# Second chunk's down products in PSUM banks 0 and 1, and positions shifted for the one-hot

## Chip, cores and metric

One core of one Trainium2 chip. The metric is the device time of one execution in microseconds (us), the median of three runs. The kernel before takes 1719.06 us (1718.17 to 1720.07).

## The reference

A transformer block on 1024 tokens of width 1024 in fp32: layer norm, a mixer (pooling branch and sliding-window attention, gated and merged), layer norm, a mixture of 64 experts with a shared expert, layer norm. The change lies in the experts:

```python
scores = sigmoid(xt @ w_router)                      # 1024 x 64
# 4 of 8 groups kept, then the top 8 experts of each token; gates = sel / sum * 2.5
# every expert e gets the tokens that chose it:
yb = (silu(xb @ w_eg[e]) * (xb @ w_eu[e])) @ w_ed[e] * gate   # 1024 -> 256 -> 1024
acc[tok] += yb
y = acc + shared_expert(xt)
```

How many tokens an expert gets depends on the data. The mean is 128.

## The kernel before

Up to about 760 us the kernel does the mixer, the router and the shared expert. Then a loop goes over the experts, four to a step (`quad`), sorted by their number of tokens in three forms: long (168 slots), middle (148 slots) and short (128 slots). Long and middle experts have two chunks of slots: the first 128 and the rest (40 or 20). In this trace eight experts are long, 28 are middle and 28 are short; after a change of form up to three experts still keep parts of the form before.

Each engine runs its own instruction stream, in order, and semaphores tie them. For expert number j the work is:

- VectorE makes a one-hot matrix (line 1509, `make_onehot`): for every token its position in the expert's list (`posm`) is compared with the slot numbers. Since one expert can be spread over several blocks, a block has a base, and before the comparison line 1670 adds the base (`btab`) to the 256 slot numbers, giving `iotab`.
- TensorE multiplies the one-hot with token numbers and gates (`make_list`, line 918), VectorE turns this into indices (lines 1518 to 1525), GpSimd gathers the token rows (lines 628 and 632).
- TensorE transposes the gathered rows into banks 0 and 1 (line 923; in the long form the second chunk into bank 2, line 927). ScalarE copies banks 0 and 1 to `xgT` (line 1166, semaphore `xgT_taken`). In the middle form VectorE transposes the second chunk itself (line 1675).
- TensorE does the gate and up products into banks 3 and 4 (line 935). ScalarE takes the sigmoid (1194), VectorE makes `h_full` (1678, 1680), ScalarE its high part (1200), VectorE the low part (1684, 1686).
- TensorE does the down products (`down`), one half of the 1024 columns in bank 5 and the other in bank 6. First chunk: 12 matmuls, line 972. Second chunk: 8 matmuls, line 968, in the same two banks. It therefore waits until VectorE (line 1638, bank 5) and ScalarE (line 1180, bank 6) have emptied them (`y_taken`). Then ScalarE copies the second chunk's low rows out (`y_low`, line 1185) and VectorE adds them to the high rows (line 1644).
- ScalarE and VectorE split the next down weights into high and low parts (`wd_hi` line 1205, `wd_lo` line 1690); wd_hi may only be overwritten once the down products of the expert before are done.
- GpSimd scatters the result with an adding DMA (line 653). SyncE loads the weights, 3 MB an expert, in two buffers (lines 518 to 523).

The loop is software-pipelined by a fixed order in the code. In step j TensorE does: list of expert j+1, gate and up products of j, transposes of j+1, down products of j-1 (`behind(down, ...)`). VectorE does in step j: indices of j+1, line 1670 and the one-hot of j+3, line 1675 for j+1, the h products of j, the emptying of the down products of j-1 (`take_y`, lines 1638 and 1644), and wd_lo of j. ScalarE: sigmoid of j, copies of the transposes of j+1, h_hi of j, `take_y` of j-1 (lines 1180 and 1185), wd_hi of j.

Of the kernel before, what the change touches and what calls it, by code (L numbers as in the profile page):

```python
# [61 lines left out]
def build(nc, x, ln0_g, ln0_b, w_in, b_in, w_pool, pool_scale, attn_sinks, w_br_pool, w_br_attn,  # L62
# [15 lines left out]
    with ctx:  # L78
# [100 lines left out]
        block_no = at("block_no", l0 + 13 * KB + 128, [P, 1])  # L179
        iotab = at("iotab", l0 + 14 * KB, [P, WIDE])  # L180
        gidx = [at(f"gidx{j}", l0 + 15 * KB + 64 * j, [P, NC], i32) for j in range(2)]
# [131 lines left out]
        y_ready = sem("y_ready")  # L313
        y_taken = [sem(f"y_taken{h}") for h in range(2)]
        y_low_ready = sem("y_low_ready")
        h_cleared = sem("h_cleared")
# [225 lines left out]
        def _(pool):  # L542
# [103 lines left out]
            def scatter(it, j, slots, slots_before):  # L646

                for h in range(2):
                    wait(pool, y_taken[h], it * 8 + 2 * (j + 1))
                wait_scattered(pool, it, j - 1, slots, slots_before)  # L650
                pool.sem_inc(pool_turn, 1)
                for c, (_, size) in enumerate(chunks_of(slots)):
                    gp.indirect_dma_start(out=acc_dram[:, :],  # L653
                                          out_offset=bass.IndirectOffsetOnAxis(ap=sidx[j][0:size, c:c + 1], axis=0),
                                          in_=ysb[j % 2][0:size, c, :], in_offset=None,
                                          compute_op=ALU.add).then_inc((scattered, scattered_rest)[c][j], 16)
# [39 lines left out]
        def _(pe):  # L696
# [260 lines left out]
            def down(it, j, slots, slots_before):  # L957
# [3 lines left out]
                for c, (s0, size) in enumerate(chunks_of(slots)):  # L961
                    for h in range(2):
                        wait(pe, y_taken[h], it * 8 + 2 * j + c)
                        for f in range(NF):
                            if c:
                                both = low_of(form(j, 3, slots, slots_before)) + size
                                for n, b in enumerate((wd_hi, wd_lo)):
                                    last = mm(bank[5 + h][0:both, :], h_hi[j % 2][:, f, s0:s0 + both], b[:, f, h * HALF:(h + 1) * HALF],  # L968
                                              start=f + n == 0, stop=f == NF - 1 and n == 1)
# [7 lines left out]
            def quad(it, slots, slots_before):  # L977

                for j in range(QUAD):
# [18 lines left out]
                    if rows_of == SLOTS:  # L998
                        wait(pe, gathered_rest[(j + 1) % 2], it * 32 + 16 * ((j + 1) // 2 + 1))
                    transposes((j + 1) % 2, rows_of)  # L1000
                    behind(down, it, j, slots, slots_before)
# [20 lines left out]
        def _(act):  # L1022
# [153 lines left out]
            def take_y(it, j, slots, slots_before):  # L1176
                wait(act, sidx_ready, it * 4 + (j + 1))
                wait_scattered(act, it, j - 2, slots, slots_before)
                wait(act, y_ready, it * 16 + 4 * j + 2)
                A(ysb[j % 2][:, 0, HALF:D], bank[6][:, :], ACT.Copy, scale=sgate[j][:, 0, :]).then_inc(y_taken[1], 1 if slots > SHORT else 2)  # L1180
                if slots > SHORT:
                    low, size = low_of(form(j, 3, slots, slots_before)), slots - SHORT
                    for h in range(2):
                        wait(act, y_ready, it * 16 + 4 * j + 3 + h)
                        A(y_low[0:size, h, :], bank[5 + h][low:low + size, :], ACT.Copy,  # L1185
                          scale=sgate[j][low:low + size, 1, :]).then_inc(y_low_ready, 1)
# [46 lines left out]
        def _(dve):  # L1233
# [270 lines left out]

            def make_onehot(e, slots):

                w = WIDE if slots > SHORT else SHORT
                slot, base = (posm[:, e, :], iotas) if isinstance(e, int) else (posm[:, bass.ds(e, 1), :].rearrange("p o t -> p (o t)"), iotab)
                v.tensor_tensor(onehot[:, :, 0:w], slot.rearrange("p (t o) -> p t o", o=1).to_broadcast([P, NT, w]),  # L1509
                                base[:, 0:w].rearrange("p (o s) -> p o s", o=1).to_broadcast([P, NT, w]),  # L1510
                                ALU.is_equal).then_inc(onehot_ready, 1)
# [15 lines left out]
            for i in range(2):  # L1527
                if i:
                    dve.wait_ge(list_ready, i)
                make_onehot(i, SLOTS)  # L1530
                dve.wait_ge(list_ready, i + 1)
                make_index(i, SLOTS, lambda ins, q: link(ins))
            make_onehot(2, SLOTS)

# [100 lines left out]
            def take_y(it, j, slots, slots_before):  # L1635
                wait_scattered(dve, it, j - 2, slots, slots_before)
                wait(dve, y_ready, it * 16 + 4 * j + 1)
                v.tensor_scalar(ysb[j % 2][:, 0, 0:HALF], bank[5][:, :], sgate[j][:, 0, :], None,  # L1638
                                ALU.mult).then_inc(y_taken[0], 1 if slots > SHORT else 2)
                if slots > SHORT:  # L1640
                    size = slots - SHORT
                    for h in range(2):
                        wait(dve, y_low_ready, it * 8 + 2 * j + h + 1)
                        v.scalar_tensor_tensor(ysb[j % 2][0:size, 1, h * HALF:(h + 1) * HALF], bank[5 + h][0:size, :], sgate[j][0:size, 1, :],  # L1644
                                               y_low[0:size, h, :], ALU.mult, ALU.add).then_inc(y_taken[h], 1)

            def quad(it, slots, slots_before):

                for j in range(QUAD):
# [19 lines left out]
                    e3 = j + 3 if known else dve.value_load(etab[0:1, at3], min_val=0, max_val=NE - 1)  # L1669
                    chain(v.tensor_scalar(iotab[:, :], (iotas_m if slots == MIDDLE else iotas)[:, :], btab[:, at3], None, ALU.add), 6)  # L1670
                    make_onehot(e3, slots)
                    if form(j, 2, slots, slots_before) == MIDDLE:
# [87 lines left out]
```

## Time and profile before

| | before |
|---|---|
| median of 3 runs | 1719.06 us (1718.17 to 1720.07) |
| the profiled execution | 1715.72 us |
| its span | 1713.9 us |
| TensorE busy | 1517.8 us (89%) |
| VectorE busy | 953.4 us (56%) |
| ScalarE busy | 563.5 us (33%) |
| GpSimd busy | 470.9 us (27%) |
| mean granted TensorE clock | 0.958 of 2.4 GHz |

The durations of the trace are those of one execution, whose own time is 1715.72 us. Matmuls are pipelined: the end of each is modelled, so that its duration is longer than the distance to the start of the next. In the timelines a row gives the start, the duration, the engine, the line, the operation with its tiles and shapes, and in brackets the idle time ahead of it with the instruction that ended it. "PEclk" is the granted share of TensorE's full clock.

### The profile page before, as it was taken

What the parts mean: (1) busy time and instruction counts of PE and PEld (TensorE: products, weight loads), DVE (VectorE), ACT (ScalarE), POOL (GpSimd) and SP (SyncE); (2) the same over time, 40 slices, a digit from 0 to 9 for tenths busy, and PEclk for the clock granted to TensorE, in tenths of its full rate; (3) what the DMA queues carried; (4) which work ended last, traced back from release to release, by engine and by line L of the source; (5) the groups of instructions that cost most, each with busy time, mean ns of one, the idle gap of its engine ahead of it and who ended that gap; (6) DMA issues with size and microseconds to landing.
All of it is one profiled execution on the core that took longest, in us unless ns stands there. A gap on an engine that the chain in (4) does not pass through costs nothing.

```text
span 1713.9 us, 27103 instructions
## 1 busy us (share of the span) xinstructions
PE 1517.8 (89%) x9566; PEld 1297.9 (76%) x9567; DVE 953.4 (56%) x1853; ACT 563.5 (33%) x910; POOL 470.9 (27%) x303
## 2 busy tenths in 40 slices
PE   4999579999999698789999989999999999999960
PEld 3786447888887576578888877877788899999960
DVE  6322782112226945875556666666666666666646
ACT  4323772111114022103233343334333334433332
POOL 0030000000002847023334444444444322222214
PEclk9999789999999899989999999999999999999985
DMA  4111001111115122457798888888889999999964
GB/s 154 37 50 49 1 1 33 45 47 49 49 50 197 35 95 82 172 175 254 230 277 261 284 297 277 273 284 293 283 266 290 308 380 378 374 373 368 377 185 196
DMA packets 111421, 335.37 MB, mean 196 GB/s; under 512 B 11649, under 2 KB 51103, under 8 KB 94967
## 3 DMA queue, kind: packets, MB, share of 16 engines
q1 hardware_dynamic: 88471, 257.31, 39.7%
q0 software_dynamic: 22880, 77.12, 18.6%
q8 instruction: 45, 0.74, 0.2%
q14 instruction: 25, 0.20, 0.0%
HBM read 283.27 MB, written 51.12 MB: 195 GB/s over the span
## 4 chain that ended last, share of the span: by engine, by line
PE 57%; DVE 17%; issue 12%; ACT 7%; DMA 5%; DVEq 1%; ACTq 0%; SPq 0%; POOLq 0%
PE bank L719 24%; PE bank L935 15%; PE bank L835 5%; PE bank L968 4%; DMA W<-in_w_exp_up_dram 4%; ACT wd_hi L1205 3%; PE bank L972 3%; DVE ysb L1638 2%; PE bank L923 1%; DVE xgT L1675 1%; DVE small L1330 1%; PE bank L763 1%; ACT h_hi L1200 1%; DVE S_sb L1327 1%; PE bank L918 1%
## 5 line engine op out<-in xcount | busy, mean ns | idle before, releaser
L935 PE MATMUL bank<-xgT,W 128*128 128x148 f32 (+2 forms) x4096 | 518.5, 288 | 3.6 <-DMA W<-in_w_exp_up_dram 1.5
L935 PEld LDWEIGHTS bank<-xgT,W 128*128 128x128 f32 x4096 | 506.5, 192 | 5.0 <-issue 3.4
L719 PE MATMUL bank<-XT,u_hi 128*128 128x512 f32 x992 | 307.7, 392 | 3.4 <-DVE XT L1407 1.8
L653 POOL DMA_INDIRECT acc_rows<-ysb,sidx x100 | 174.9, 1749 | 411.5 <-DVE ysb L1644 244.0
L719 PEld LDWEIGHTS bank<-XT,u_hi 128*128 128x128 f32 x992 | 186.6, 189 | 43.6 <-issue 3.4
L1690 DVE TENSOR_TENSOR wd_lo<-W,wd_hi 128x2048 fp32r<-128x2048 f32 x64 | 146.7, 2292 | 110.1 <-ACT wd_hi L1205 110.1
L719 PE MATMUL bank<-XT,u_lo 128*128 128x512 f32 x496 | 193.7, 391 | 0.0
L1265 DVE TENSOR_TENSOR u_lo<-u_raw,u_hi 128x1024 fp32r<-128x1024 f32 x45 | 61.6, 1376 | 236.4 <-ACT u_hi L1034 236.4
L1194 ACT ACTIVATE sig<-bank 128x296 f32<-128x296 f32 (+2 forms) x64 | 26.0, 407 | 389.7 <-PE bank L935 389.7
L632 POOL DMA_INDIRECT xg<-x_rows,gidx x77 | 96.5, 1253 | 208.1 <-DVE gidx L1525 200.2
L584 POOL TENSOR_TENSOR xh<-xh,g1b 128x1024 f32<-128x1024 f32 x8 | 22.6, 2823 | 416.9 <-DVE xh L1390 416.9
L1205 ACT ACTIVATE wd_hi<-W 128x2048 fp32r<-128x2048 f32 x64 | 122.0, 1906 | 0.9
L1509 DVE TENSOR_TENSOR onehot<-posm,iotab 128x2048 bf16<-128x2048 f32 (+1 forms) x63 | 114.5, 1818 | 9.4 <-DVE iotab L1670 0.2
L972 PE MATMUL bank<-wd_hi,h_hi 128*128 128x512 f32 x256 | 107.1, 418 | 5.0 <-DVE wd_lo L1690 5.0
L719 PEld LDWEIGHTS bank<-XT,u_lo 128*128 128x128 f32 x496 | 93.5, 189 | 19.6
L972 PE MATMUL bank<-wd_hi,h_lo 128*128 128x512 f32 x256 | 101.1, 395 | 0.0
L972 PE MATMUL bank<-wd_lo,h_hi 128*128 128x512 f32 x256 | 100.7, 393 | 0.0
L1166 ACT ACTIVATE xgT<-bank 128x512 f32<-128x512 f32 x130 | 70.6, 596 | 78.2 <-PE bank L927 52.4
L1644 DVE SCALAR_TENSOR_TENSOR ysb<-bank,sgate,y_low 20x512 f32<-20x512 f32 (+1 forms) x72 | 53.2, 740 | 76.6 <-ACT y_low L1185 76.6
L968 PE MATMUL bank<-wd_hi,h_hi 128*52 128x512 f32 (+2 forms) x144 | 58.5, 406 | 33.3 <-DVE ysb L1638 33.0
L1109 ACT ACTIVATE gate_sb<-bank,cols 128x512 f32<-128x512 f32 x32 | 22.1, 690 | 190.9 <-PE bank L719 190.9
L1185 ACT ACTIVATE y_low<-bank,sgate 20x512 f32<-20x512 f32 (+1 forms) x72 | 49.0, 681 | 57.9 <-PE bank L968 57.9
(291 smaller groups left out, 2212.5 us busy)
## 6 DMA issues: line engine op xcount, KB each, us to landing
W<-in_w_exp_gate_dram SPq DMA_DIRECT2D x64, 1024.0 KB, 8.8
W<-in_w_exp_up_dram SPq DMA_DIRECT2D x64, 1024.0 KB, 11.0
W<-in_w_exp_down_dram SPq DMA_DIRECT2D x64, 1024.0 KB, 8.8
u_raw<-in_w_in_dram SPq DMA_DIRECT2D x26, 512.0 KB, 4.0
xin<-in_x_dram SPq DMA_DIRECT2D x8, 512.0 KB, 4.7
xh<-in_x_dram SPq DMA_DIRECT2D x8, 512.0 KB, 12.5
x_rows<-xh SPq DMA_DIRECT2D x8, 512.0 KB
acc_rows<-xh SPq DMA_DIRECT2D x8, 512.0 KB, 2.8
```

What stands on the lines that cost most here:

```text
L632: gp.indirect_dma_start(out=xg[r][0:size, c, :], out_offset=None, in_=x1_dram[:, :], in_offset=bass.IndirectOffsetOnAxis(ap=gidx[r][0:size ...
L653: gp.indirect_dma_start(out=acc_dram[:, :], out_offset=bass.IndirectOffsetOnAxis(ap=sidx[j][0:size, c:c + 1], axis=0), in_=ysb[j % 2][0:si ...
L719: last = mm(out, (hi, lo)[a][:, cols_of(k)], rhs_of(k, b), start=i + q == 0, stop=i == len(chunks) - 1 and q == 2)
L835: last = mm(bank[2 * tt + n][:, :], XT[:, half, a, k, tt * P:(tt + 1) * P], (hi, lo)[b][:, n * HALF:(n + 1) * HALF], start=k + q == 0, sto ...
L935: last = mm(bank[3 + q][:, f * SLOTS:f * SLOTS + slots], W[j][:, q * 2048 + c * FF + f * P:q * 2048 + c * FF + (f + 1) * P], xgT[j][:, c, ...
L968: last = mm(bank[5 + h][0:both, :], h_hi[j % 2][:, f, s0:s0 + both], b[:, f, h * HALF:(h + 1) * HALF], start=f + n == 0, stop=f == NF - 1 ...
L972: last = mm(bank[5 + h][:, :], a[:, f, 0:P], b[:, f, h * HALF:(h + 1) * HALF], start=f + n == 0, stop=f == NF - 1 and n == 2)
L1166: A(xgT[r][:, 4 * q:4 * q + 4, 0:SHORT], bank[q][:, :].rearrange("p (c s) -> p c s", c=4), ACT.Copy).then_inc(xgT_taken, 1)
L1205: A(wd_hi[:, :, :], W[r][:, 4096:6144].rearrange("p (f d) -> p f d", f=NF), ACT.Copy).then_inc(wd_hi_ready, 1)
L1265: v.tensor_tensor(lo[:, :], raw[:, :], hi[:, :].bitcast(f32), ALU.subtract).then_inc(unit_split, 1)
L1509: v.tensor_tensor(onehot[:, :, 0:w], slot.rearrange("p (t o) -> p t o", o=1).to_broadcast([P, NT, w]), base[:, 0:w].rearrange("p (o s) -> ...
L1690: v.tensor_tensor(wd_lo[:, :, :], W[r][:, 4096:6144].rearrange("p (f d) -> p f d", f=NF), wd_hi[:, :, :].bitcast(f32), ALU.subtract).then_ ...
```

## The change

Two edits in the loop over experts.

1. The second chunk's down products go to banks 0 and 1, which hold the transposes of the next expert until ScalarE has copied them. They wait for that copy (`xgT_taken`) and no longer for `y_taken`. The reads of lines 1185 and 1644 follow to banks 0 and 1. A new semaphore, `y_rest_taken`, counts line 1644; the next transposes and the scatter wait for it. `y_taken` now counts the first chunk alone, one per expert.
2. Line 1670 subtracts the block's base from the eight positions of each partition (`pos_in`, 128x8) where it added it to the 256 slot numbers (`iotab`, 128x256). `make_onehot` compares `pos_in` with the slot numbers as they are.

```diff
-        iotab = at("iotab", l0 + 14 * KB, [P, WIDE])
+        pos_in = at("pos_in", l0 + 14 * KB, [P, NT])
+        y_rest_taken = sem("y_rest_taken")
@@ scatter (GpSimd)
                 for h in range(2):
-                    wait(pool, y_taken[h], it * 8 + 2 * (j + 1))
+                    wait(pool, y_taken[h], it * 4 + (j + 1))
+                if slots > SHORT:
+                    wait(pool, y_rest_taken, it * 8 + 2 * (j + 1))
@@ down (TensorE)
-                        wait(pe, y_taken[h], it * 8 + 2 * j + c)
+                        if c:
+                            wait(pe, xgT_taken, it * 8 + 2 * (j + 3))
+                        else:
+                            wait(pe, y_taken[h], it * 4 + j)
-                                    last = mm(bank[5 + h][0:both, :], h_hi[j % 2][:, f, s0:s0 + both], ...
+                                    last = mm(bank[h][0:both, :], h_hi[j % 2][:, f, s0:s0 + both], ...
@@ quad (TensorE)
+                    if slots > SHORT or slots_before > SHORT and j < 2:
+                        wait(pe, y_rest_taken, it * 8 + 2 * (j - 1))
                     transposes((j + 1) % 2, rows_of)
@@ take_y (ScalarE)
-                A(ysb[j % 2][:, 0, HALF:D], bank[6][:, :], ...).then_inc(y_taken[1], 1 if slots > SHORT else 2)
+                A(ysb[j % 2][:, 0, HALF:D], bank[6][:, :], ...).then_inc(y_taken[1], 1)
-                        A(y_low[0:size, h, :], bank[5 + h][low:low + size, :], ACT.Copy,
+                        A(y_low[0:size, h, :], bank[h][low:low + size, :], ACT.Copy,
@@ make_onehot (VectorE)
-            def make_onehot(e, slots):
+            def make_onehot(pos, slots):
-                slot, base = (posm[:, e, :], iotas) if isinstance(e, int) else (posm[:, bass.ds(e, 1), :].rearrange("p o t -> p (o t)"), iotab)
-                v.tensor_tensor(onehot[:, :, 0:w], slot.rearrange("p (t o) -> p t o", o=1).to_broadcast([P, NT, w]),
-                                base[:, 0:w].rearrange("p (o s) -> p o s", o=1).to_broadcast([P, NT, w]),
+                v.tensor_tensor(onehot[:, :, 0:w], pos.rearrange("p (t o) -> p t o", o=1).to_broadcast([P, NT, w]),
+                                (iotas_m if slots == MIDDLE else iotas)[:, 0:w].rearrange("p (o s) -> p o s", o=1).to_broadcast([P, NT, w]),
@@ take_y (VectorE)
-                                ALU.mult).then_inc(y_taken[0], 1 if slots > SHORT else 2)
+                                ALU.mult).then_inc(y_taken[0], 1)
-                        v.scalar_tensor_tensor(ysb[j % 2][0:size, 1, ...], bank[5 + h][0:size, :], sgate[j][0:size, 1, :],
-                                               y_low[0:size, h, :], ALU.mult, ALU.add).then_inc(y_taken[h], 1)
+                        v.scalar_tensor_tensor(ysb[j % 2][0:size, 1, ...], bank[h][0:size, :], sgate[j][0:size, 1, :],
+                                               y_low[0:size, h, :], ALU.mult, ALU.add).then_inc(y_rest_taken, 1)
@@ quad (VectorE)
-                    chain(v.tensor_scalar(iotab[:, :], (iotas_m if slots == MIDDLE else iotas)[:, :], btab[:, at3], None, ALU.add), 6)
-                    make_onehot(e3, slots)
+                    pos3 = posm[:, e3, :] if known else posm[:, bass.ds(e3, 1), :].rearrange("p o t -> p (o t)")
+                    chain(v.tensor_scalar(pos_in[:, :], pos3, btab[:, at3], None, ALU.subtract), 6)
+                    make_onehot(pos_in[:, :], slots)
```

## Rows read from the trace of the kernel before

**Rows 1.** Page, part 1: busy time, share of the span, instructions.
```profile
PE 1517.8 (89%) x9566; PEld 1297.9 (76%) x9567; DVE 953.4 (56%) x1853; ACT 563.5 (33%) x910; POOL 470.9 (27%) x303
```

**Rows 2.** Busy time by stretch, granted clock, DMA share, GB/s.
```profile
core 0: us, PE busy (x) PEld busy (x) DVE busy (x) ACT busy (x) POOL busy (x), PEclk, DMA share, GB/s
825.00:842.00 17.00, 16.38 (x100) 15.79 (x101) 7.47 (x14) 2.73 (x4) 6.85 (x4) 0.80 0.73 198
1000.00:1100.00 100.00, 92.01 (x685) 80.10 (x683) 66.66 (x129) 37.01 (x52) 44.72 (x26) 1.00 0.88 283
1400.00:1500.00 100.00, 99.34 (x820) 92.81 (x819) 61.14 (x136) 39.13 (x54) 23.89 (x18) 1.00 1.03 376
```

**Rows 3.** TensorE's groups by shape, 780 to 1670 us: busy, mean, idle before.
```profile
L968 PE MATMUL bank<-wd_hi,h_hi 128*52 128x512 f32 x100 | 40.4, 404 | 29.6 <-DVE ysb L1638 29.6
...
L968 PE MATMUL bank<-wd_hi,h_hi 128*104 128x512 f32 x32 | 13.3, 414 | 1.5 <-DVE ysb L1638 1.4
...
L968 PE MATMUL bank<-wd_hi,h_hi 128*84 128x512 f32 x12 | 4.9, 409 | 2.2 <-DVE ysb L1638 2.0
```

**Rows 4.** Waits, 700 to 1700 us: total, times, longest.
```profile
PE bank L968 <- DVE ysb L1638: 33.0, 34, 1.5
```

**Rows 5.** Chain that ended last, 1045 to 1075 us: start, duration, what.
```profile
1053.32 0.76 DVE ysb L1638
1054.12 2.08 PE bank L968 x8
...
1056.92 1.92 ACT wd_hi L1205
```

**Rows 6.** TensorE's timeline, 1052 to 1070 us.
```profile
1054.12 0.43 PE L968 MATMUL bank<-wd_hi,h_hi 128*52 128x512 f32 x1 [1.45 <-DVE ysb L1638]
...
1056.44 8.30 PE L935 MATMUL bank<-xgT,W 128*128 128x148 f32 x64
1064.58 1.04 PE L923 MATMUL bank<-ident,xg 128*128 128x128 f32 x8
...
1067.75 0.39 PE L972 MATMUL bank<-wd_lo,h_hi 128*128 128x512 f32 x1
1067.98 0.39 PE L972 MATMUL bank<-wd_hi,h_lo 128*128 128x512 f32 x1
1069.72 0.43 PE L968 MATMUL bank<-wd_hi,h_hi 128*52 128x512 f32 x1 [1.35 <-DVE ysb L1638]
```

**Rows 7.** VectorE's timeline, 1045 to 1078 us.
```profile
1058.87 2.29 DVE L1690 TENSOR_TENSOR wd_lo<-W,wd_hi 128x2048 fp32r<-128x2048 f32 x1 [1.19 <-ACT wd_hi L1205]
...
1062.12 0.16 DVE L1521 TENSOR_TENSOR tmp<-tmp,trash 128x2 f32<-128x2 f32 x1
...
1063.62 0.35 DVE L1670 TENSOR_SCALAR iotab<-iotas_m,btab 128x256 f32<-128x256 f32 x1 [0.83 <-issue]
1064.13 2.29 DVE L1509 TENSOR_TENSOR onehot<-posm,iotab 128x2048 bf16<-128x2048 f32 x1
...
1067.49 0.46 DVE L1680 TENSOR_TENSOR h_full<-sig,bank 128x296 f32<-128x296 f32 x1
...
1068.92 0.74 DVE L1638 TENSOR_SCALAR ysb<-bank,sgate 128x512 f32<-128x512 f32 x1
```

**Rows 8.** ScalarE's timeline, 1045 to 1078 us.
```profile
1065.66 1.09 ACT L1166 ACTIVATE xgT<-bank 128x512 f32<-128x512 f32 x2 [0.46 <-PE bank L923]
1067.98 0.45 ACT L1200 ACTIVATE h_hi<-h_full 128x296 fp32r<-128x296 f32 x1 [1.24 <-DVE h_full L1680]
1068.40 0.69 ACT L1180 ACTIVATE ysb<-bank,sgate 128x512 f32<-128x512 f32 x1
...
1071.82 0.68 ACT L1185 ACTIVATE y_low<-bank,sgate 20x512 f32<-20x512 f32 x1 [0.24 <-PE bank L968]
1072.52 1.91 ACT L1205 ACTIVATE wd_hi<-W 128x2048 fp32r<-128x2048 f32 x1
```

**Rows 9.** Page, part 6: DMA issues, count, KB each, us to landing.
```profile
W<-in_w_exp_up_dram SPq DMA_DIRECT2D x64, 1024.0 KB, 11.0
```

**Rows 10.** TensorE's timeline, 780 to 860 us, where the loop's second quad begins.
```profile
825.49 1.41 PE L918 MATMUL bank<-vlist,onehot 128*128 x16 [1.72 <-issue]
```

More of the change, by code:

```diff
@@ L967, in down @@
                                 for n, b in enumerate((wd_hi, wd_lo)):
-                                    last = mm(bank[5 + h][0:both, :], h_hi[j % 2][:, f, s0:s0 + both], b[:, f, h * HALF:(h + 1) * HALF],
+                                    last = mm(bank[h][0:both, :], h_hi[j % 2][:, f, s0:s0 + both], b[:, f, h * HALF:(h + 1) * HALF],
                                               start=f + n == 0, stop=f == NF - 1 and n == 1)
@@ L1179, in take_y @@
                 wait(act, y_ready, it * 16 + 4 * j + 2)
-                A(ysb[j % 2][:, 0, HALF:D], bank[6][:, :], ACT.Copy, scale=sgate[j][:, 0, :]).then_inc(y_taken[1], 1 if slots > SHORT else 2)
+                A(ysb[j % 2][:, 0, HALF:D], bank[6][:, :], ACT.Copy, scale=sgate[j][:, 0, :]).then_inc(y_taken[1], 1)
                 if slots > SHORT:
@@ L1529, in _ @@
                     dve.wait_ge(list_ready, i)
-                make_onehot(i, SLOTS)
+                make_onehot(posm[:, i, :], SLOTS)
                 dve.wait_ge(list_ready, i + 1)
                 make_index(i, SLOTS, lambda ins, q: link(ins))
-            make_onehot(2, SLOTS)
+            make_onehot(posm[:, 2, :], SLOTS)
             dve.wait_ge(x1_stored, 16 * (NT + 4))
@@ L1643, in take_y @@
                         wait(dve, y_low_ready, it * 8 + 2 * j + h + 1)
-                        v.scalar_tensor_tensor(ysb[j % 2][0:size, 1, h * HALF:(h + 1) * HALF], bank[5 + h][0:size, :], sgate[j][0:size, 1, :],
-                                               y_low[0:size, h, :], ALU.mult, ALU.add).then_inc(y_taken[h], 1)
+                        v.scalar_tensor_tensor(ysb[j % 2][0:size, 1, h * HALF:(h + 1) * HALF], bank[h][0:size, :], sgate[j][0:size, 1, :],
+                                               y_low[0:size, h, :], ALU.mult, ALU.add).then_inc(y_rest_taken, 1)
             def quad(it, slots, slots_before):
```

## The prediction

> **What bounds the kernel now.** I read the busy shares first [rows 1]: TensorE 89%, VectorE 56%. The change touches only the loop over experts, from 760 us on, so I read that loop stage by stage [rows 2]. The reader sees two regimes. In the last one (28 experts of at most 128 slots; 1400 to 1500 us stands for it) TensorE is busy 99%: nothing that VectorE does can be seen there. In the middle one (experts of up to 148 slots, two chunks; 1000 to 1100 us) TensorE is busy 92% at full granted clock, and VectorE 67%. The missing 8% are what the change can reach. The matmuls by shape [rows 3] say where they are: all of it stands ahead of line 968, the second chunk's down products, and is released by VectorE's line 1638, which empties bank 5. It is 29.6 + 1.4 + 2.0 = 33.0 us. The counts give the experts: four hi matmuls each, so 25 of the middle form (52), 8 of the long form (104) and 3 of the transition (84), 36 in all. The waits [rows 4] give the same 33.0 us in 34 pieces, the longest 1.5.
>
> The chain of waits of one such expert [rows 5] runs VectorE 1638, TensorE 968, then line 1205 on ScalarE: with the one-hot, the products of h and line 1638 in VectorE's order this closes a ring. One expert shows it in time. TensorE [rows 6]: the last matmuls of line 972 start at 1067.75 and 1067.98, the next would start 0.23 later, but line 968 starts at 1069.72. VectorE [rows 7] reaches line 1638 only at 1068.92, since it stands behind the one-hot (2.29 us) and everything after it. From 1054.12 to 1069.72 the period is 15.60 us; of these 1.74 - 0.23 = 1.51 are the stall. So TensorE's own work in a middle expert is 14.09 us.
>
> **Part 1, the second chunk's products in banks 0 and 1.** What goes: the wait of line 968 for lines 1638 and 1180. The idle time in the trace is 33.0 us, but it counts from the modelled end of a matmul (0.39 us) and not from the pitch (0.23, [rows 6]), so each of the 34 stalls that show as idle is 0.16 longer: 34 x 0.16 = 5.4. The first matmul behind a stall also takes 0.43 instead of 0.39 [rows 6]: 34 x 0.04 = 1.4, which I count at half, 0.7, since its end is modelled. Together 33.0 + 5.4 + 0.7 = 39.1 us. This is the gain if nothing else is late.
>
> What comes in its place, wait by wait (times from the start of the transposes, line 923, at 1064.58 in the expert shown):
> - Line 968 waits for ScalarE's copies of banks 0 and 1 (line 1166). They run from 1065.66 for 1.09 us [rows 8], so they end at 2.17. Line 968 now wants to start at 3.40 + 0.23 = 3.63. Margin 1.5 us, cost nothing.
> - The next transposes (line 923) wait for line 1644 of the expert before to have emptied banks 0 and 1. Before, the second y_low ends at 1072.50 [rows 8] and line 1644 follows it, as long as line 1638 (0.74), so it ends at 8.7; it moves 1.5 earlier, to about 7.2; the transposes come at 14.1. Margin 7 us. Behind that wait stand the first chunk's down products, so a miss would cost TensorE fully, but it is far.
> - Line 972 waits for line 1638 and line 1180 of the expert before: these end at about 5.1 and are wanted one period later. Nothing.
> - GpSimd's scatter has one more wait, on the same line 1644 as before; it starts earlier with it. One more register-computed wait per expert on TensorE's and GpSimd's sequencers lies under the 64 matmuls of line 935, which are queued ahead of it; uncovered it could cost at most the 0.83 us that VectorE stands at its own register work [rows 7], 28 x 0.83 = 23 us.
>
> What is late next? VectorE and ScalarE still form a ring without TensorE's stall. From wd_lo (line 1690) at 1058.87 to the end of h_full at 1067.95 is 9.08 us [rows 7]; the new position op takes 0.19 off, 8.89. Then ScalarE [rows 8]: h_hi 0.03 later, line 1180 0.42 behind it, the first y_low 0.70 behind that, the second 0.70, wd_hi 0.70 (1071.82 to 1072.52), and wd_lo 1.95 behind wd_hi (1056.92 in [rows 5] to 1058.87). Sum 8.89 + 0.03 + 0.42 + 3 x 0.70 + 1.95 = 13.39 us. That is 0.7 under TensorE's 14.09. So TensorE becomes the bound of the middle stage and keeps the whole 39 us, with little to spare.
>
> In the long form the stall is only 1.4 us over eight experts and 0.16 each; it goes too, and is in the sum.
>
> **Part 2, positions shifted.** A 128x256 add (0.35 us, [rows 7]) becomes a 128x8 subtract. The trace has no 128x8 one; the nearest rows are the 128x2 ops at 0.16, the other end is 0.35. I take 0.16, nearest in size. The register address of the expert's row now stands ahead of this op, not of the one-hot; it is the same sequencer work. The one-hot itself keeps shape and 2.29 us. Up to 0.19 us per expert off VectorE. Beside part 1 it is worth nothing, since TensorE hides it; if the ring above bound, it would be 0.19 x 28 = 5 us. It can't cost: below nothing would need the small op to be longer than the large one.
>
> **DMA.** The transfers per expert stay. In the middle stage the queues are busy 0.88 of the time [rows 2], 13.7 us of 15.60; at 14.09 us that is 0.97. In the short stage the share is 1.03 at 376 GB/s with TensorE at 99%; the middle's 283 GB/s become 313. A gate-up load is issued when its buffer's products end and lands 11 us later [rows 9], against two periods less the 8.1 us of line 935 [rows 6], 20 us, until it is wanted. I charge nothing. The Trainium skill (Perfetto Trace Analysis, Identifying the Most-Contended Engine) judges DMA by the bandwidth it reaches and calls the occupancy of 16 engines misleading. By that rule there is 376 - 313 = 63 GB/s of room; by occupancy alone hardly any, and the stage would stop near 13.7 us, still under TensorE's 14.09.
>
> **Sum.** The profiled execution took 1715.72 us (span 1713.9). 1715.7 - 39.1 = 1676.6. The median of the runs is 1719.06, 3.3 above it; the same gain there gives 1680.0. I forecast 1680 us.
>
> **Rivals.**
> 1. The ring of VectorE and ScalarE, or DMA, binds between the two periods. For it: 0.7 us of margin on a ring of a dozen handovers, and DMA at 0.97. Against it: its parts are read off rows. At a period of 14.8 instead of 14.1, 0.7 x 28 = 20 us are given back: 1700; with 0.3 us, 8 us: 1688.
> 2. A wait takes the full place of the old one: line 968 stands until ScalarE's copies (line 1166) are done as late as bank 5 was. That takes copies ending at 5.1 instead of 2.17. For it: they share ScalarE with everything of the stage. Against: ScalarE is idle ahead of them in [rows 8]. It also covers the case that the change doesn't do what it says. 1719.
> 3. Slower: TensorE's clock does not hold when the gaps go. Place: the 28 middle experts. From 825 to 842 us it was granted 0.80 [rows 2], between the levels of 1.2 and 2.4 GHz, behind a gap of 1.72 us in which the engine stood idle at the top of the loop [rows 10]. At that mean the middle expert takes 14.09 / 0.80 = 17.6 us, 28 x 2.0 = 56 us more than now, 1775 us. It decides below a granted mean of 14.09 / 15.60 = 0.90. Against: the denser short stage has 1.00, and so has the middle now. The Trainium skill (TensorE: Matmul & The Clock Gate, What's actually happening) says that activity releases the throttle and idleness brings it, which turns this rival round: the trace agrees, with 1.00 at 99% busy [rows 2].
>
> **Chances and range.** Forecast (within 1674 to 1686) 0.73; rival 1, 0.19; rival 2, 0.04; rival 3, 0.04. The range of 8 in 10 takes the smaller half of rival 1: 1674 to 1692. A measurement can tell 0.2%, 3.4 us, from no change. Faster 0.73 + 0.19 + a little of rival 2's partial cases = 0.93; same 0.03; slower 0.04.
>
> **What would show it.** Right: line 968 directly behind line 972 (0.23 us from start to start), no idle ahead of it, middle period 14.1 to 14.3, TensorE busy 99% there at clock 1.00, line 1638 still at about the same place but nobody waiting for it, DMA share about 0.96, short stage unchanged, the small op at 0.16. Wrong: idle ahead of line 968 released by line 1166 (rival 2); idle ahead of 935, 923 or 972 released by VectorE, or by a load (rival 1); clock under 1 in the middle (rival 3); a short stage with more waiting for loads than now.

## The result, and the profile after

The changed kernel takes 1663.07 us (median of 4 runs, 1661.15 to 1688.03; the highest is a disturbed run, which this median counts and the ratio leaves out). The kernel before took 1718.95 us beside it. The ratio is 0.9671 (95% interval 0.9652 to 0.9690). The gain is 56 us where 39 were forecast, and the time lies 11 us under the stated range. The profiled execution took 1662.89 us with a span of 1661.1, against 1715.72 and 1713.9 before.

The kernel after has other line numbers: 968 is 974, 972 is 978, 918 is 921, 935 is 938, 923 is 926, 1638 is 1645, 1180 is 1188, 1185 is 1193, 1644 is 1651, 1670 is 1678.

The page of the changed kernel, busy time by engine (answers to [rows 1]):

```profile
PE 1495.5 (90%) x9566; PEld 1290.0 (78%) x9567; DVE 949.1 (57%) x1853; ACT 564.4 (34%) x910; POOL 462.2 (28%) x303
```

The shares hardly move; the stages do. Below, the same three stretches of the loop, cut at the start of the same expert's transposes in both kernels: the step in which the second quad begins, 25 middle experts, 26 short ones. The columns are those of [rows 2]. First the kernel before:

```profile
816.49:839.07 22.58, 20.52 (x119) 18.41 (x118) 10.09 (x19) 6.20 (x9) 7.83 (x5) 0.85 0.86 259
940.12:1329.40 389.28, 358.82 (x2702) 313.01 (x2701) 258.05 (x501) 146.62 (x200) 173.45 (x100) 1.00 0.87 283
1358.45:1649.48 291.03, 289.49 (x2395) 271.07 (x2394) 179.80 (x390) 113.08 (x156) 68.28 (x53) 1.00 1.02 368
```

The changed kernel:

```profile
816.39:833.48 17.09, 16.87 (x119) 15.33 (x118) 10.37 (x19) 6.20 (x9) 7.43 (x5) 1.00 0.94 276
928.07:1278.31 350.24, 350.24 (x2702) 312.94 (x2701) 256.43 (x501) 147.64 (x200) 168.85 (x101) 1.00 0.97 315
1304.10:1596.49 292.39, 289.66 (x2394) 271.04 (x2393) 177.32 (x391) 112.74 (x156) 67.47 (x53) 1.00 1.02 367
```

The reader sees 25 middle experts in 350.24 us, 14.01 each, with TensorE busy without a break; before they took 15.57 each. But TensorE's busy time in the middle stage fell too, by 8.6 us, for the same number of matmuls. Some 4.5 of that (25 x 0.18) is the modelled end and the slower first matmul behind each stall, which the sum had; the rest was in no term. And the second quad's step lost 5.5 us where hardly any idle time ahead of line 968 was. The gain has a part that no idle time showed.

TensorE's timeline of the changed kernel, one middle expert (answers to [rows 6]):

```profile
1057.37 0.39 PE L978 MATMUL bank<-wd_lo,h_hi 128*128 128x512 f32 x1
1057.60 0.39 PE L978 MATMUL bank<-wd_hi,h_lo 128*128 128x512 f32 x1
1057.82 0.39 PE L974 MATMUL bank<-wd_hi,h_hi 128*52 128x512 f32 x1
...
1059.64 0.56 PE L921 MATMUL bank<-vlist,onehot 128*128 x16
1060.05 8.30 PE L938 MATMUL bank<-xgT,W 128*128 128x148 f32 x64
```

The second chunk follows the first at the pitch of 0.22 us. VectorE of the same expert (answers to [rows 7]) shows what part 2 did, and that line 1645 comes 0.5 us after the second chunk has begun, with nobody waiting:

```profile
1053.31 0.23 DVE L1678 TENSOR_SCALAR pos_in<-posm,btab 128x8 f32 x1 [0.90 <-issue]
1053.58 2.29 DVE L1516 TENSOR_TENSOR onehot<-pos_in,iotas_m 128x2048 bf16<-128x2048 f32 x1
...
1058.37 0.74 DVE L1645 TENSOR_SCALAR ysb<-bank,sgate 128x512 f32<-128x512 f32 x1
```

A table over the steps of the loop says where the time went. A step runs from the start of one expert's transposes to the next one's. The numbers are worked out from TensorE's timelines.

| steps | before, us | after, us | gain | forecast |
|---|---|---|---|---|
| 1, 2, 4, 5, 6 (long), mean of one | 17.32 | 16.30 | 1.02 x 5 | 0.38 each |
| 3 (the second quad begins) | 22.58 | 17.09 | 5.5 | 0.4 |
| 7 to 9, in all | 49.0 | 45.7 | 3.3 | |
| 10 to 34 (middle), mean of one | 15.57 | 14.01 | 1.56 x 25 | 1.4 each |
| 35, 36 | 29.1 | 25.8 | 3.3 | |
| 37 to 62 (short), in all | 291.0 | 292.4 | -1.4 | 0 |
| all | 867.6 | 812.7 | 54.9 | 39.1 |

The span gained 52.8: the loop's first transposes came at 783.78 in this execution and at 781.91 before. In the other kernels that left the stages ahead of the loop alone they came between 781.7 and 785.8, so that is no effect of the change.

```profile
L984 PEldq TENSOR_LOAD <-etab x1: 308/308/308, 862.3 to 862.3; - x1
L918 PE MATMUL bank<-vlist,onehot x16: 165/166/179, 863.5 to 864.3; 128*128 x16
L918 PEldq FUSED_REGOPS  x8: 46/46/46, 863.2 to 864.0; - x8
```

The same of the changed kernel, 851.5 to 859 us:

```profile
L990 PEldq TENSOR_LOAD <-etab x1: 310/310/310, 853.1 to 853.1; - x1
L921 PE MATMUL bank<-vlist,onehot x16: 165/165/178, 856.5 to 856.8; 128*128 x16
L921 PEldq FUSED_REGOPS  x8: 46/46/46, 854.0 to 855.0; - x8
```

After the change the sequencer has finished the list's addresses 1.5 us before the list runs. Before it, the addresses were computed while the list ran, so that the list went at the sequencer's pace. The load at 862.3 came just after ScalarE's line 1180 had emptied bank 6, which it did from 861.42 to 862.11. Line 968 itself ran from 861.59 on. ScalarE and TensorE of the same expert, before:

```profile
861.42 0.69 ACT L1180 ACTIVATE ysb<-bank,sgate 128x512 f32<-128x512 f32 x1 [1.16 <-PE bank L972]
```

```profile
861.59 0.48 PE L968 MATMUL bank<-wd_hi,h_hi 128*104 128x512 f32 x1 [0.20 <-DVE ysb L1638]
```

### The profile page after: what moved, and what is told of

Its sections match the earlier page's. It is cut to its first block, busy times and chain, and to the rows that moved or that the text cites. A ratio compares the mean times of both kernels' runs of the same rounds, so it can differ in the third digit from the quotient of the medians.

```text
span 1661.1 us, 27024 instructions
## 1 busy us (share of the span) xinstructions
PE 1495.5 (90%) x9566; PEld 1290.0 (78%) x9567; DVE 949.1 (57%) x1853; ACT 564.4 (34%) x910; POOL 462.2 (28%) x303
## 4 chain that ended last, share of the span: by engine, by line
PE 79%; DVE 10%; DMA 6%; ACT 3%; issue 2%; SPq 0%; ACTq 0%; DVEq 0%; POOLq 0%
PE bank L938 28%; PE bank L722 25%; PE bank L978 9%; DMA W<-in_w_exp_up_dram 5%; PE bank L838 5%; PE bank L974 4%; PE bank L926 3%; PE bank L921 1%; DVE S_sb L1335 1%; DVE small L1338 1%; PE bank L766 1%; DVE XT L1389 1%; PE bank L880 1%; DVE accin L1723 1%; PE bank L930 1%
## 5 line engine op out<-in xcount | busy, mean ns | idle before, releaser
L926 PE MATMUL bank<-ident,xg 128*128 128x128 f32 x520 | 67.7, 273 | 0.0
L1516 DVE TENSOR_TENSOR onehot<-pos_in,iotas_m 128x2048 bf16<-128x2048 f32 x28 | 64.2, 2293 | 1.0
L1188 ACT ACTIVATE ysb<-bank,sgate 128x512 f32<-128x512 f32 x64 | 44.0, 687 | 57.4 <-PE bank L978 56.9
```

The source lines that it names most:

```text
L926: last = nc.tensor.transpose(bank[c // 4][:, (c % 4) * P:(c % 4 + 1) * P], xg[r][:, 0, c::ND], ident[:, :])
L1516: v.tensor_tensor(onehot[:, :, 0:w], pos.rearrange("p (t o) -> p t o", o=1).to_broadcast([P, NT, w]), (iotas_m if slots == MIDDLE else iot ...
```

## The experiments

The theory after the result: TensorE's sequencer stops at a wait until it is met. The matmuls already issued then run out, and what the sequencer has to do behind the wait (the load, 16 addresses, at a new quad the loop's branch) is no longer covered. The rival is the prediction's own accounting: a wait costs the time for which TensorE stands idle at it. The step times below are those of the profiled execution, the medians those of the timed runs. The runs were taken on several occasions, with the kernel before beside them at 1717.75 to 1719.17 us.

| kernel | long | step 3 | middle | short, 26 | loop | median |
|---|---|---|---|---|---|---|
| before | 17.32 | 22.58 | 15.57 | 291.0 | 867.6 | 1718.95 |
| after | 16.30 | 17.09 | 14.01 | 292.4 | 812.7 | 1663.07 |
| part 1 alone | 16.30 | 17.04 | 14.01 | 292.3 | 812.6 | 1671.75 |
| part 2 alone | 17.30 | 22.61 | 15.33 | 291.3 | 861.6 | 1711.99 |
| after, both old waits | 17.40 | 22.63 | 15.37 | 291.5 | 863.9 | 1714.44 |
| after, wait for bank 5 only | 16.86 | 20.78 | 15.42 | 291.7 | 858.1 | 1709.55 |
| after, wait for bank 6 only | 17.44 | 22.53 | 15.34 | 290.0 | 861.4 | 1714.18 |
| the same, fixed list row | 16.51 | 18.69 | 14.31 | 298.0 | 830.1 | 1677.26 |
| after, own wait | 16.68 | 20.64 | 14.44 | 291.7 | 830.8 | 1682.35 |
| the same, fixed list row | 16.64 | 17.89 | 14.31 | 291.8 | 823.8 | 1682.97 |
| after, fixed list row | 16.30 | 16.30 | 14.01 | 297.1 | 816.6 | 1666.63 |
| before, fixed list row | 16.75 | 20.27 | 15.60 | 292.2 | 861.3 | 1712.28 |
| before, bounds loaded first | 17.25 | 17.73 | 15.56 | 291.0 | 862.2 | 1718.11 |
| before, row number loaded early | 16.75 | 21.29 | 15.60 | 294.7 | 865.8 | 1718.45 |

**Part 1 alone.**

```diff
-                    chain(v.tensor_scalar(pos_in[:, :], pos3, btab[:, at3], None, ALU.subtract), 6)
-                    make_onehot(pos_in[:, :], slots)
+                    chain(v.tensor_scalar(iotab[:, :], (iotas_m if slots == MIDDLE else iotas)[:, :], btab[:, at3], None, ALU.add), 6)
+                    make_onehot(e3, slots)
```

> Part 1 alone (banks 0 and 1); the one-hot still compares positions with slot numbers that a 128x256 add has shifted. Theory (TensorE bounds the middle stage after the change, VectorE has slack): the time of the changed kernel, 1663 us, within 2. Rival (the ring of VectorE and ScalarE was the binding one and the shorter position op gave part of the extra gain): 0.24 us x 28 experts, some 7 us slower, 1668 to 1672.

The profiled execution took 1662.4 us and has the steps of the changed kernel to 0.1 us in the loop. The other runs took 1671 to 1675 us (ratio 0.9744, 0.9727 to 0.9760). By the trace part 2 has no share; by these timed runs it could have one. The last experiment below, with the kernels beside each other, answers it.

**Part 2 alone.** The kernel before, with the lines above the other way round.

> Part 2 alone (positions shifted), second chunk still in banks 5 and 6. In the changed kernel the one-hot starts 0.27 us after the start of the position op, before it was 0.51 after the add. Theory (before the change the middle stage went at the pace of the ring through line 1638): 0.24 us x 24 to 28 middle experts = 6 to 7 us faster than before, 1712 us. Rival (TensorE's own work bounded): 1719, no change.

Measured: middle steps 15.33 instead of 15.57, 0.24 us less, as worked out; 1711.99 us (ratio 0.9960, 0.9921 to 0.9998). So the ring through line 1638 did set the pace of the middle stage before.

**The old waits back, banks 0 and 1 kept.**

```diff
                         if c:
                             wait(pe, xgT_taken, it * 8 + 2 * (j + 3))
+                            wait(pe, y_taken[h], it * 4 + (j + 1))
```

> The changed kernel, where the second chunk's products stay in banks 0 and 1 but wait in addition for lines that empty banks 5 and 6, as they did before. Theory (the wait is the whole matter, not which bank is written): as part 2 alone, 1712 us, within 4, with the gap at the loop's second quad back. Rival (part of the gain comes from the banks or from the other waits that moved): clearly under 1700.

Measured: every kind of step as with part 2 alone, within 0.15 us; 1714.44 us (0.9968, 0.9946 to 0.9989). The bank that is written does not matter in itself. With the old waits back the kernel keeps only what part 2 is worth by itself; the rest of the gain is the wait.

**One of the two old waits: bank 5, then bank 6.** The trace of before names only VectorE's line 1638 (bank 5) as what line 968 waited for. The two are taken apart. First the wait for bank 5 alone.

```diff
+                            if h == 0:
+                                wait(pe, y_taken[0], it * 4 + (j + 1))
```

> The changed kernel, where only the first half waits in addition for VectorE to have emptied bank 5 (the wait that the trace of before names). Theory (the wait for bank 5 makes the middle stage's ring, the one for bank 6 costs the long experts their sequencer's lead): middle steps as with part 2 alone, 15.3; long steps 16.7, not 17.3; second quad's step 20 to 21: 1703 to 1707 us. Rival (the wait for bank 5 is the whole of it): 1712 to 1714, long steps 17.3.

Measured 1709.55 us (0.9946, 0.9911 to 0.9982). Middle steps 15.42, at the ring's pace; long steps 16.86, and step 3 at 20.78. The steps follow the theory; the median lies 2.5 us above the range given, and the span of the profiled execution, 1703.5, in it.

Then the wait for bank 6 alone.

```diff
+                            if h == 1:
+                                wait(pe, y_taken[1], it * 4 + (j + 1))
```

> The changed kernel, where only the second half (bank 1) of the second chunk's products waits in addition for ScalarE to have emptied bank 6, as before the change. In the changed trace that is done at about the moment when TensorE would start this half. Theory (TensorE's sequencer stops at a wait until it is met; from there only the 4 matmuls of this half, 0.9 us, cover the register load and the list's computed addresses): nearly no stall, 0.1 to 0.2 us, but the list 0.4 to 0.6 us longer; long steps 16.9 to 17.2 instead of 16.30, middle 14.3 to 14.6 instead of 14.01, gap and lower clock at the second quad back: 1676 to 1686 us. Rival (a wait costs what TensorE stands still): 36 x 0.15 = 5 us, 1668.

Measured 1714.18 us (0.9965, 0.9949 to 0.9982). This is the experiment that decides, and it lies outside what either side expected: a wait at which TensorE hardly stands costs nearly as much as both together. TensorE's timeline of this kernel, one middle expert:

```profile
1101.30 0.39 PE L976 MATMUL bank<-wd_lo,h_hi 128*52 128x512 f32 x1
1101.65 0.41 PE L976 MATMUL bank<-wd_hi,h_hi 128*52 128x512 f32 x1
...
1102.35 0.39 PE L976 MATMUL bank<-wd_lo,h_hi 128*52 128x512 f32 x1
...
1102.72 1.28 PE L921 MATMUL bank<-vlist,onehot 128*128 x16
1103.90 8.29 PE L938 MATMUL bank<-xgT,W 128*128 128x148 f32 x64
```

ScalarE in the same window:

```profile
1100.82 0.69 ACT L1190 ACTIVATE ysb<-bank,sgate 128x512 f32<-128x512 f32 x1 [1.33 <-PE bank L980]
```

And the sequencer:

```profile
L992 PEldq TENSOR_LOAD <-etab x1: 302/302/302, 1101.8 to 1101.8; - x1
L921 PEldq FUSED_REGOPS  x8: 46/46/51, 1102.6 to 1103.5; - x8
```

Bank 6 is emptied at 1101.51, and the second half starts at 1101.65 instead of 1101.53: a stall of 0.12 us. But the sequencer comes to its load at 1101.8. The last of the four matmuls left starts at 1102.35, and the first address is there at 1102.6. The list starts 0.14 late and takes 1.18 us to the next products, where it took 0.41. Together some 1.0 us for a stall of 0.12, and nothing in it is long enough to be booked as idle. Middle steps of this sort take 15.01 to 15.17 us against 14.01; every fourth, with the loop's branch, takes 15.4 to 15.7.

Two of these fourth steps took 17.31 and 17.35 us, and that is a second price: behind the branch and a slow list the clock fell. In one of them the 64 products took 9.96 us instead of 8.29, at a mean granted clock of 0.83 of 2.4 GHz:

```profile
1085.86 1.25 PE L921 MATMUL bank<-vlist,onehot 128*128 x16 [0.43 <-issue]
1087.18 9.96 PE L938 MATMUL bank<-xgT,W 128*128 128x148 f32 x64
```

So the mean of 15.34 is near the 15.33 of part 2 alone by coincidence: there VectorE's ring sets the pace, here the sequencer and, twice, the clock. The waits of TensorE over the loop in this kernel show no line 976 at all:

```profile
PE bank L921 <- issue: 4.6, 8, 2.0
PE bank L938 <- DMA W<-in_w_exp_up_dram: 0.9, 3, 0.3
```

What shows it is the busy time of the list, 842 to 1325 us, here of before, of after and of this kernel, in this order:

```profile
L918 PE MATMUL bank<-vlist,onehot 128*128 x496 | 22.1, 168 | 0.2
```

```profile
L921 PE MATMUL bank<-vlist,onehot 128*128 x512 | 18.1, 166 | 0.0
```

```profile
L921 PE MATMUL bank<-vlist,onehot 128*128 x496 | 39.3, 171 | 2.7 <-issue 2.3
```

The mean of one matmul is nearly the same; the group's busy time is not, since the matmuls no longer overlap.

**The same, with a fixed list row.** The list reads expert 0's row of the table of tokens and gates, without a computed address. The gates are then another expert's; the tokens, and so the work, are the same.

```diff
-                        row = vlist[:, e, t, :] if isinstance(e, int) else vlist[:, bass.ds(e, 1), t, :].rearrange("p o l -> p (o l)")
+                        row = vlist[:, e if isinstance(e, int) else 0, t, :]
```

> The same with the list always reading expert 0's row (gates wrong, tokens right). Theory: the address work is most of the price: long steps 16.4 to 16.6, 1667 to 1671 us. Rival (it is the register load or the wait): within 3 us of the run without the fixed row.

Measured 1677.26 us (0.9760, 0.9706 to 0.9814): 37 us back. Long steps 16.51, as expected; middle steps 14.31, and none at a lower clock (14.17 to 14.80 us each). The median is 6 us over the range given, of which the short experts account for 5.6 (298.0 against 292.4).

**TensorE waits for itself.** No other engine is in play: ahead of the second chunk it waits for its own first-chunk products.

```diff
+                            if h == 0:
+                                wait(pe, y_ready, it * 16 + 4 * j + 2)
```

> The changed kernel, where TensorE ahead of the second chunk's products also waits for the end of its own first-chunk products. No other engine is waited for. Theory (a wait there costs TensorE its sequencer's lead: behind it only 8 matmuls are left to cover the register load and the 16 list matmuls with computed addresses): stall 0.36 us plus 0.6 us of slower list per expert, as the long experts showed before, 36 x 1.0 = 36 us, plus up to 4.4 at the second quad: 1695 to 1703 us, line 921's 16 matmuls over 0.9 us long. Rival (the wait costs only its stall): 36 x 0.36 = 13 us, 1676 us, line 921 at 0.56.

Measured 1682.35 us (0.9796, 0.9780 to 0.9812), with the loop 18.1 us over the changed kernel. Both sides missed: the theory gave twice as much, the rival 13. Three middle steps of four cost 0.30, every fourth, where the loop's branch is added, 0.8. So most of this loss is the stall itself, as the rival says of an ordinary step. The reason is the place of the wait. It stands ahead of all eight matmuls, 1.9 us, and these nearly cover the sequencer's work. The long experts before had shown 1.0 because they had the second wait as well, with four matmuls behind it. This miss led to the two runs above.

With the fixed row:

> As the run with TensorE's own wait, but the list matmuls always read expert 0's row instead of a row addressed by a register (the gates are then wrong, the token numbers right, so that the work is the same). Theory (the price above the stall is the register-computed addresses of the list, 16 x 46 ns = 0.7 us when they are not covered): back to the stall alone, 1676 to 1682 us, line 921 near 0.5 us. Rival (it is the register load or something else): within 3 us of the run without the fixed row.

The steps follow: all middle steps 14.31, step 3 at 17.89 instead of 20.64, the loop 7.0 us shorter. The remaining 11.1 us over the changed kernel are for the most part the stall, 0.3 a step. (The expectation counts 16 address computations of 46 ns; the trace has eight.) The profiled execution took 1673.67 us. The other runs scattered from 1676 to 1690 us (0.9811, 0.9770 to 0.9852), so the median tells nothing here.

**The fixed row in the changed kernel and in the kernel before.**

> The changed kernel with the fixed row (gates wrong, tokens right). Theory (in the changed kernel the sequencer's lead covers the address work): 1663 us within 1. Rival (address work is on the path there too): 0.2 us or more per expert, 1650 or less.

> The kernel before with the fixed row (gates wrong, tokens right). Theory: in the long experts, where TensorE bounds, 0.6 us less each for 7, and less or no gap and clock dip at the second quad (0 to 4 us); in the middle experts the stall grows by what the list loses, since the ring through line 1638 sets the pace: together 1710 to 1715 us. Rival (the list's slowness costs in all of them): 0.4 x 28 more, about 1703 us.

In the changed kernel nothing but step 3 gets shorter, by 0.8 us: the addresses are covered. The median, 1666.63 us, is above the forecast, and the short experts took 297.1 us instead of 292.4. In the kernel before, the long steps lose 0.57 us and step 3 loses 2.3; the middle steps stay at 15.6, since there the ring sets the pace and the stall takes what the list gives up. Median 1712.28 us (0.9994, 0.9964 to 1.0023); two of its runs at 1730 widen the interval, so this rests on the steps of one execution.

**The row number loaded early, in the kernel before.** The table load moves ahead of the down products, in three steps of four.

```diff
                     transposes((j + 1) % 2, rows_of)
+                    if j < QUAD - 1:
+                        e_next = row_of(it, j + 1)
                     behind(down, it, j, slots, slots_before)
```

> The kernel before, where TensorE loads the next expert's number ahead of the down products instead of behind them, in three steps of four. Theory (the load, 0.3 to 0.5 us of the sequencer, stands uncovered behind the waits of the second chunk): the long steps concerned 0.4 to 0.5 us shorter than 17.32, the middle ones unchanged, since their ring through VectorE sets the pace: 1715 to 1717 us. Rival (the load is covered and only the addresses are not): steps unchanged, 1718.7.

Measured: long steps 16.75 instead of 17.32, middle steps unchanged; 1718.45 us (0.9995, 0.9950 to 1.0040). The load is a part of the price as the addresses are. Up to the short experts the loop is 5.4 us shorter, and these give back 3.7 (294.7).

**The loop's bounds loaded first, in the kernel before.**

```diff
-            quad(0, SLOTS, SLOTS)
             pe.wait_ge(tables_ready, 1)
             long_quads = pe.value_load(n_quads[0:1, 3:4], min_val=1, max_val=MAX_QUADS - 5) + 1
...
+            quad(0, SLOTS, SLOTS)
```

> The kernel before, with TensorE's three register loads of the loop bounds moved ahead of the first quad. Theory (the 22.58 us step between 816.49 and 839.07, 5.2 longer than its neighbours, is a 1.7 us gap of TensorE's sequencer at the loop's entry plus the half clock that follows it): gap under 1 us, no stretch at a lower clock, step 17.5 to 18.5, 1714 to 1715 us. Rival (the gap is the loop's entry or code, not these loads; or the clock dips for another reason): step within 0.5 of 22.6, 1718 to 1719.

The local forecast held: step 3 fell from 22.58 to 17.73, with no lower clock in it. The time did not: 1718.11 us (0.9996, 0.9986 to 1.0006). The loads only moved. TensorE's timeline of this kernel at the start of the loop:

```profile
762.77 0.57 PE L918 MATMUL bank<-vlist,onehot 128*128 128x6 bf16 x16 [6.22 <-issue]
779.06 11.04 PE L935 MATMUL bank<-xgT,W 128*128 128x168 f32 x64 [1.22 <-ACT xgT L1169]
```

and of the kernel before:

```profile
757.91 0.57 PE L918 MATMUL bank<-vlist,onehot 128*128 128x6 bf16 x16 [3.12 <-DVE xh L1540]
772.71 9.36 PE L935 MATMUL bank<-xgT,W 128*128 128x168 f32 x64 [1.22 <-ACT xgT L1169]
```

The gap is 3.1 us longer there, and the products behind it are slow. The first transposes came 8.0 us later, and the loop took 5.4 less.

**Both kernels again, and the large add put back.** Changed kernel, part 1 alone, and the changed kernel with a 128x240 add into an unused tile ahead of the small subtract, all three beside each other.

> The changed kernel again, beside part 1 alone on the same chip. Both theories: its own time, 1661 to 1665 us, if the chip of the first measurement and this one agree.

> Part 1 alone again. Its profiled execution took 1662.4 us and had the steps of the changed kernel, its other four took 1671 to 1675. Theory A (part 2 is worth nothing, and the four were slower for what the chip's memory did at that time): within 2 us of the changed kernel in this call. Theory B (the 128x256 add costs some executions time that the profiled one does not show): 7 to 12 us slower than the changed kernel here too.

> The changed kernel with both: VectorE also does a 128x240 add like the old one, into a tile that nobody reads, ahead of the small subtract. Theory A: within 2 us of the changed kernel, since the middle ring at about 13.8 us stays under TensorE's 14.01. Theory B: 7 to 12 us slower, as part 1 alone.

Measured: 1671.63 us (0.9735, 0.9705 to 0.9766), 1667.33 (0.9715, 0.9687 to 0.9742) and 1670.12 (0.9736, 0.9701 to 0.9771). The three agree within their intervals, and all have middle steps of 14.01. So part 2 has no share that these runs can tell, and the slower runs of part 1 alone were not its doing. But the changed kernel took 1663 to 1680 us here, and not 1661 to 1665: its single runs scatter over 17 us, the kernel before beside it over 5 (1715.29 to 1720.70). That is no property of the changed kernel alone, as the kernel before had single runs of up to 1738.45 us beside other experiments (1714.74 to 1738.45 over 23 runs). The gain is between 46 and 56 us, by occasion. Where the scatter shows in a trace at all, it is in the short experts. In the profiled execution with the extra add they took 294.8 us instead of 292.1, and TensorE waited there for gathered rows, which it did in neither profiled execution of the changed kernel:

```profile
PE bank L927 <- DMA xg<-x_rows,gidx: 3.4, 3, 1.8
PE bank L939 <- DMA W<-in_w_exp_up_dram: 1.2, 4, 0.3
```

The changed kernel's executions of 1675 us and more were not profiled. That they lose their time in the same place is likely and not shown.

## Why the prediction was wrong, point by point

- **Where the time was to be had:** held. Line 968 stood behind line 1638, and putting the old waits back takes the gain away again, but for the 4 us that part 2 is worth by itself then.
- **No wait takes the old one's place:** held. The changed kernel shows no idle time ahead of lines 926, 974 or 978 in the middle stage, and middle steps of 14.01 us where 14.09 had been read off one expert.
- **VectorE's and ScalarE's ring at 13.39 us stays under TensorE:** held as a bound. Even without part 2, with 0.24 us more in the ring, the middle steps are 14.01.
- **Part 2 worth nothing beside part 1, up to 0.19 us per expert where the ring binds:** the first held within what the runs can tell, the second came out at 0.24. The small op took 0.23 us, not 0.16 but inside the bounds. What it saves is the distance from its start to the one-hot's, 0.27 instead of 0.51.
- **DMA:** the share came to 0.97 and the rate to 315 GB/s, as forecast (0.97, 313). The middle stage kept all of its gain. The rule of the Trainium skill (Perfetto Trace Analysis, Identifying the Most-Contended Engine) to judge by bandwidth agrees with that, but nothing here tells it from the occupancy: by that too the prediction had the stage at 13.7 us, under TensorE's 14.0. The short experts did not come out unchanged: 1.4 us longer, up to 6 in other profiled kernels of this pace. But a kernel of the old pace (row number loaded early) had 3.7 us more there as well, so that the denser stage is the cause is not shown.
- **The step that failed: "It is 33.0 us", made 39.1 by the pitch, as all that the wait costs.** The sum took the idle time at line 968 for the price of the wait. The price has a second term, the sequencer's lead, which was written off in one sentence: register work "lies under the 64 matmuls of line 935". That is true of the new wait ahead of the transposes, and it was not asked of the old wait, behind which stand only four or eight matmuls and then the load, the addresses and the branch. In the long experts the term is 0.63 us (list to products 1.04 instead of 0.41), in every fourth middle one 0.5. In the middle experts it cost nothing by itself, since VectorE's ring set the pace: with the fixed row the steps of the kernel before stay at 15.60. But it filled a part of the ring's slack that would else have shown as idle time at line 968. So the sum of idle times with its corrections books some 34.5 us for 25 middle experts, where the prediction's own period gives 25 x 1.51 = 37.8, and 39.0 came. Over steps 1 to 36 the loop gained 56.2 us where 39.1 were booked: 3.2 of the difference in five long steps, 5.1 in step 3, 4 to 5 in the middle ones, the rest in steps 7 to 9, 35 and 36.
- **Step 3 was in view and was misread.** [Rows 10] shows a gap of 1.72 us with "issue", and [rows 2] a clock of 0.80 behind it (0.85 over the whole step). The prediction used them for the rival of a slower clock, as a thing that the change might bring. It was a thing that the change removed: with its lead back, the sequencer does most of the loop's entry under the matmuls (0.8 us remain, which the fixed row takes away), 0.22 us of idle time are left in the step, and the granted clock stays at 1.00. At 0.85 over 22.58 us, some 3.4 us were the clock alone, an estimate from these two numbers.
- **The chances:** a larger gain was in none of the cases. All rivals looked for what could be given back, none for what the stall hid.

## What to carry to other kernels

Idle time ahead of an instruction is the least that a wait costs. Look at what the sequencer has to do behind the wait (loads of registers, computed addresses, a loop's branch) and at how many matmuls stand between to cover it; where the work behind is longer than the cover, a wait that is met almost in time can cost as much as a long one (long steps of 17.44 us with the wait for bank 6 only, 17.40 with both). Such a loss hides in the busy time: compare the distance between starts of the same group in steps with and without the wait, and read the sequencer's own rows. When two waits stand close, taking one away may bring almost nothing and both a lot: from the kernel with both, 1714.44 us, the one brought 0.3 us, the other 4.9, both together 43 to 51.

## What the runs showed of the hardware that was not expected

- TensorE's sequencer runs ahead of its matmuls, and a wait ends the lead. In the changed kernel the load of the next row came at 1056.9, with eleven matmuls (1057.14 to 1059.41) still to start ahead of the list; with the wait for bank 6 it came at 1101.8, with three (1101.89 to 1102.35).
- A matmul of the list with a computed address takes about 0.07 us from start to start (1.18 us for 16) when the sequencer has no lead, against 0.026 when the addresses are ready (0.41 us for 16).
- Clock after short gaps, in step 3, one execution each: behind 1.72 us of idle time and a slow list the granted clock of the step was 0.85, behind 1.1 us (own wait) 0.92, behind 1.0 us (own wait, fixed row) 1.00. The length of the gap does not decide alone: behind 1.90 us (wait for bank 6 only, fixed row, 0.49 us from list to products) the clock stayed at 1.00, behind 1.73 us (row number loaded early) it was 0.92, and in a middle step 0.43 us with a slow list was followed by 0.83. The Trainium skill (TensorE: Matmul & The Clock Gate, What's actually happening) ties the slow level to idleness; the trace agrees in part, since a gap came ahead of each lower clock, but the gap of 1.90 us had none behind it.
- DMA is busy 0.97 of the time in the denser middle stage, 1.02 in the short one. The profiled short stage took between 290.0 and 298.0 us in all these kernels. The four longest (294.7 to 298.0 us) waited for gathered rows, 1.9 to 5.3 us in all, and one of them has the old pace of the middle stage.
